# Expert routing of a fused two-block forward pass: the first group's gather in two parts around expert 0's first weight slot, and the first search round reading PSUM

## The diff under test

Three edits, all in both expert stages:

- the gather of group 0 only is cut: blocks 0 to 3 where it was, blocks 4 to 7 behind the last matmul of expert 0's first half, after the signal that frees that half's slot. Groups 1 to 3 keep theirs in one piece;
- the copy of the affinities into `scan_a` goes, and the first MAX8 and MATCH_REPLACE8 read `rank_bank` in PSUM; their result goes to `scan_b`, and from the second round on the buffers alternate as before;
- the memset of `ones` moves ahead of VectorE's wait for the transposes.

```diff
-        def gather_pe(pe, chosen_at):
-            for k in range(KD):
+        def gather_pe(pe, chosen_at, ks=range(KD)):
+            for k in ks:
...
-            gather_pe(pe, lambda t: pick_g[:, t, :])
+            gather_pe(pe, lambda t: pick_g[:, t, :], range(4))
...
                         if half == 0:
                             spent(mm, na)
+                            if first and e == 0:
+                                gather_pe(pe, lambda t: pick_g[:, t, :], range(4, KD))
                         else:
                             mm.then_inc(expert_gu, 1)
...
+            nc.vector.memset(ones, 1.0)
             v.wait_ge(route_pe, s + 2)
-            nc.vector.memset(ones, 1.0)
-            step(v, nc.vector.tensor_copy(scan_a, rank_bank[l][0][0:E, 0:T]))
-            src, dst = scan_a, scan_b
+            src, dst = rank_bank[l][0][0:E, 0:T], scan_b
             for _ in range(CAP // 8):
                 step(v, nc.vector.max(top8, src))
                 step(v, nc.vector.match_replace(dst, top8, src, -1.0))
-                src, dst = dst, src
+                src, dst = dst, (scan_a if dst is scan_b else scan_b)
```

## The computation

```python
def ec_moe(h, w_router, w_gate, w_up, w_down):
    b, s, d = h.shape
    cap = EC_FACTOR * s // N_EXPERTS                      # 32
    aff = jax.nn.softmax(jnp.einsum('bsd,de->bse', h, w_router), axis=-1)
    gates, idx = lax.top_k(aff.transpose(0, 2, 1), cap)
    xs = jax.vmap(lambda hb, ib: hb[ib])(h, idx)
    g = jnp.einsum('becd,edf->becf', xs, w_gate)          # 1024 -> 512
    u = jnp.einsum('becd,edf->becf', xs, w_up)
    y = jnp.einsum('becf,efd->becd', jax.nn.silu(g) * u, w_down)
    y = y * gates[..., None]
    ...
```

## Baseline

| | us |
|---|---|
| median of 3 runs | 1672.04 |
| lowest, highest run | 1664.42, 1673.15 |
| the profiled execution | 1669.61 |
| its span | 1667.5 |
| TensorE matmul busy | 1438.0 (86%) |
| VectorE busy | 922.9 (55%) |
| ScalarE busy | 684.2 (41%) |
| TensorE's mean granted clock | 0.948 of full speed |

### One profiled run, no edit

The page is one execution under the profiler, slowest core; times in us unless marked ns, Lnnn a source line. Parts: engine busy times, 40 slices in busy tenths (PEclk is TensorE's granted clock), DMA queues, the critical chain, the costliest instruction groups (busy, mean ns, idle before and its releaser), DMA issues.

```text
span 1667.5 us, 24874 instructions
## 1 busy us (share of the span) xinstructions
PE 1438.0 (86%) x9548; PEld 1117.0 (67%) x9548; DVE 922.9 (55%) x1759; ACT 684.2 (41%) x1238; POOL 35.3 (2%) x48
## 2 busy tenths in 40 slices
PE   7987866678977656799999689999899998899998
PEld 6865432356654323588887468888788888778886
DVE  5674211157741111666667857666666668766666
ACT  5371110144711001544441445555555446664443
POOL 0000000001000000100000000000000000000000
PEclk9998987998989888899999989999999999999999
DMA  9818999995289999955554224455455453455510
GB/s 390 331 58 347 387 428 428 428 428 217 90 346 402 427 428 428 417 197 202 187 202 163 107 101 167 187 201 201 152 202 201 178 200 128 176 190 202 181 71 26
DMA packets 31614, 408.65 MB, mean 245 GB/s; under 512 B 3456, under 2 KB 5632, under 8 KB 7216
## 3 DMA queue, kind: packets, MB, share of 16 engines
q1 hardware_dynamic: 29088, 404.34, 61.1%
q10 hardware_dynamic: 2448, 3.24, 0.6%
HBM read 406.50 MB, written 1.06 MB: 244 GB/s over the span
## 4 chain that ended last, share of the span: by engine, by line
PE 70%; DMA 15%; DVE 9%; ACT 4%; issue 1%; POOL 1%; DVEq 0%; SPq 0%; POOLq 0%; ACTq 0%
PE bank L1813 20%; DMA ring<-stream 15%; PE bank L1817 10%; PE bank L1845 9%; PE bank L670 5%; PE bank L1851 4%; PE bank L1589 3%; PE bank L1607 3%; PE bank L676 2%; PE bank L611 2%; PE bank L1967 2%; PE bank L638 1%; PE bank L1520 1%; DVE near_both L461 1%; PE bank L2023 1%
## 5 line engine op out<-in xcount | busy, mean ns | idle before, releaser
L529 DVE TENSOR_TENSOR unit_lo<-ring,unit_hi 128x1024 fp32r<-128x1024 f32 x324 | 394.4, 1223 | 253.6 <-ACT unit_hi L524 253.2
L524 ACT ACTIVATE unit_hi<-ring 128x1024 fp32r<-128x1024 f32 x324 | 341.8, 1062 | 376.5 <-PE bank L1817 251.5
L1813 PE MATMUL bank<-near_both,unit_hi 128*128 128x512 f32 x1408 | 360.0, 396 | 3.0 <-DVE near_both L461 2.7
L1813 PEld LDWEIGHTS bank<-near_both,unit_hi 128*128 128x128 f32 x1408 | 256.7, 188 | 61.8 <-DVE near_both L461 4.8
L1817 PEld LDWEIGHTS bank<-near_both,unit_lo 128*128 128x128 f32 x1408 | 187.3, 188 | 16.1
L1817 PE MATMUL bank<-near_both,unit_lo 128*128 128x256 f32 x1408 | 189.7, 277 | 0.0
L1589 PE MATMUL bank<-ring,work 128*32 128x256 f32 x1792 | 121.7, 424 | 55.0 <-DMA ring<-stream 55.0
L1589 PEld LDWEIGHTS bank<-ring,work 128*32 128x32 f32 x1792 | 59.5, 119 | 112.9 <-DMA ring<-stream 71.8
L1845 PE MATMUL bank<-unit_hi,act_hi 128*128 128x512 f32 x336 | 131.3, 391 | 0.0
L1845 PE MATMUL bank<-unit_hi,act_lo 128*128 128x512 f32 x336 | 131.2, 390 | 0.0
L1751 DVE TENSOR_TENSOR work<-work,bank 128x128 f32<-128x128 f32 x32 | 9.2, 288 | 165.4 <-ACT work L1661 165.4
(11 more groups left out here) (312 smaller groups left out, 1909.3 us busy)
## 6 DMA issues: line engine op xcount, KB each, us to landing
ring<-stream SPq DMA_DIRECT2D x180, 2048.0 KB, 12.2
work<-ahead SPq DMA_DIRECT2D x4, 2048.0 KB, 10.1
ahead<-ahead SPq DMA_DIRECT2D x4, 2048.0 KB, 18.0
kept_slot<-ahead SPq DMA_DIRECT2D x2, 2048.0 KB, 23.9
ring<-stream SPq DMA_DIRECT2D x4, 512.0 KB, 7.5
work<-spread ACTq DMA_DIRECT2D x2, 1024.0 KB, 13.5
x<-x_in SPq DMA_DIRECT2D x2, 512.0 KB, 4.5
work<-final_rows ACTq DMA_DIRECT2D x2, 512.0 KB, 7.7
```

The costliest lines, as they stand in the source:

```text
L524: nc.scalar.activation(high_buf(name, u), raw_unit(name, u), ACT.Copy).then_inc(hi_done, 1)
L529: low = nc.vector.tensor_tensor(low_buf(name, u), raw_unit(name, u), high_buf(name, u).bitcast(F32), ALU.subtract)
L1813: nc.tensor.matmul(out[:, :], high[:, k, :], near_both[:, :, KD - 1 - k, :], start=(k == 0), stop=False, skip_group_check=True)
```

## Timing with the edit

| | before | changed |
|---|---|---|
| median, us (20 runs each) | 1670.46 | 1675.86 |
| lowest to highest | 1664.42 to 1673.68 | 1670.41 to 1680.69 |
| profiled execution | 1669.61 | 1675.68 |
| its span | 1667.5 | 1673.6 |

The account below looks back on a forecast made before the run. TensorE's chain to group 0's end, then the weight stream, bound each expert stage. Layer terms +2.35 and +3.67 us sum to +6.0, giving 1675.6 us from the profiled execution or 1678.0 from the median; forecast 1676.5, range 1668 to 1685.

Parts of the forecast that it names:

- The sign: Start of both expert stages: slower by 6.0 us, since routing edits count only when they move group 0's end.
- The first rival: Expert stages: the stream binds from its first refill, so earlier release counts; -1.9 us, 1667.7 us; chance 0.07.
- the dry stretch: DMA ahead of group 1: weight loads run dry, nothing moving from 192.5 to 193.0 us; about 3 us longer in layer 0.
- The search: VectorE's search in routing: gains 0.45 us a layer, between -0.11 and 0.59.
- The term of 0.07 us per PSUM read: In routing's search, the first MAX8 and first MATCH_REPLACE8 each cost 0.07 us more reading PSUM than SBUF.
- The gather: Group 0's gather: every step becomes serial and both evacuations lose their cover; layer 0 takes 11.87 us against 9.07, +2.80.
- the early clock: Layer 1's gather: TensorE's clock comes up in its first stop; 12.02 us to the silu, +1.88 us for the layer.
- the late clock: Layer 1's gather: the clock needs work behind the stop, first half at 1.2 GHz, 3.62 us; +3.67 us for the layer.
- The clock didn't stay down through both stops: Rival, gather in both layers: TensorE's clock stays down through both stops; +14.5 us, 1684.1 us; chance 0.09.
- The evacuations weren't hidden: Rival, gather: both evacuations stay hidden after all, only the search's gain is left; -0.9 us, 1668.7 us; chance 0.02.

Follow-up runs that it names:

- extra_end: The kernel before with sixteen redundant gather matmuls added at the end of group 0 in each layer; 1679.35 us against 1668.43, ratio 1.0053.
- late_release: The kernel before with expert 0's first slot in group 0 freed near the end of its second half, no work added; 1670.81 us against 1668.43, ratio 1.0008.
- split_6_2: The changed kernel with the gather cut after six blocks instead of four; 1675.82 us against 1666.72, ratio 1.0055; measured again, 1672.75 against 1668.84, 1.0030.
- mid_split: The changed kernel with the gather's second part in the middle of expert 0's first half; 1675.05 us against 1666.72, ratio 1.0052.
- later_release: The kernel before with expert 0's first slot in group 0 freed in its down step; 1672.87 us against 1666.72, ratio 1.0037.

## Afterwards

### Why the prediction was right, point by point

- **The sign.** It rested on the step that an edit in routing counts when it moves the end of group 0, and not by when the first slot is freed. Both halves of it were tested, by `extra_end` and by `late_release`. The first rival, the stream bound from its first refill, fell with them, but the step holds with less room than I read: the dry stretch that I measured in layer 0 stood for both layers, and in layer 1 a release 1.7 us later already uses it up, for 0.84 us. What I had said of the refill itself didn't hold as a rule: in the first profile it is issued 7.02 and 7.01 us behind the gather's start, 0.3 and 1.0 us sooner than before (I had 0.48 for layer 0), but in the five late layers at 8.44 to 8.72 us, later than before. And the dry stretch ahead of group 1 grew by about 0.9 us in layer 0 where I had about 3, because the head start went into the gap between the first two refills. Neither changes the 36.7 us from the silu to group 1's first refill, and so neither moved the time.
- **The search.** Forecast 0.45 us a layer, measured 0.66. The term of 0.07 us per PSUM read was taken from a copy and doesn't hold for MAX8 and MATCH_REPLACE8, which take 0.42 and 0.40 us with either source; and MAX8 starts 0.04 us behind the end of the transposes, 0.07 us sooner than the memset did. The Trainium skill (VectorE: DVE Perf Modes, Rules for kernel authors) advises the copy "if you'll do many ops" on the data; the trace shows no added cost for either of the two that read PSUM here (0.42 and 0.40 us), so for them it isn't a matter of how many.
- **The gather.** At the early clock I had 11.87 and 12.02 us, measured 11.91 to 12.23; at the late clock 13.81 in layer 1 (12.02 + 1.79), measured 13.75 to 14.02 there. VectorE's scaling, which I had ending 0.74 us ahead of its next consumer as before, ends 0.38 us ahead of it (161.91 against 162.29), and is still hidden. In layer 0 I took the early clock for sure, because it had come up 3.45 us into the unbroken gather; it comes late in layer 0 as well (13.64, 13.70). Averages over all profiles are 13.18 us for the eight split layers and 9.65 (9.07 to 10.13) for fourteen unsplit ones, 3.53 us a layer. Less the search's 0.66 that is 2 x 2.87 = +5.7 us, against +6.0 forecast and +5.4 us between the medians of 20 runs. That it is so near is in part luck. The two profiled layers before (9.38 us on average) were 0.27 us shorter than the fourteen, the stretch after (12.84 on average) was forecast 0.34 us too short and the search 0.21 us too small, and the three nearly cancel. The one early and one late clock that I took happen to be near the five late layers in eight, which I couldn't know.
- **The forecast's level.** 1676.5 us against a measured median of 1675.86. The three runs shown had their median 1.6 us above that of all 20 runs; to put the forecast between the profiled execution and that median took part of this back.
- **The other rivals.** The clock didn't stay down through both stops: in the kernels cut at four blocks only the first half was ever slow, at +1.7 us, which is +3.4 us where it hits both layers. The evacuations weren't hidden, TensorE waits for both.
- **What I hadn't priced.** That the shift of the stage can move a spell of half clock from a hidden place to the last down step, 1.0 to 1.6 us. It didn't hit the changed kernel (7.93 to 7.95 us in all its profiled layers) but `split_6_2` and `mid_split`, and also `late_release` and `later_release`, whose gather isn't cut (1.93 and 0.79 us in layer 1).

**Open.** `later_release`, `mid_split` and `split_6_2` were each about 3 us slower in their set than their stretches say; the kernel before was at its fastest there (1666.72 us, against 1668.43 to 1670.46 in the others), and `split_6_2` lost its surplus in the next set. Nothing here tells whether that is chance in that set or something outside the expert stages. Code that no edit touches does scatter by more: in the fourteen profiles the first logits matmul starts at 129.61 to 133.95 us, and from the first matmul behind layer 1's expert stage to the end it is 975.5 to 979.7 us. So a difference of 3 us between two single executions says nothing, and `later_release` was profiled in its fastest run (1668.07 us). Why the clock comes up in TensorE's stop in some executions and not in others wasn't settled either; only that it does was seen.

### What to carry to other kernels

When a stage is a serial part and then a part bound by a stream, find out whether the stream runs dry between them. If it does, the earlier release of a buffer in the serial part buys only more time in which the stream stands still, and what counts is when the serial part ends; check the margin in each layer for itself. Look at the next releases too: a head start for one load is lost if the second buffer isn't free when that load ends. And before a long piece of work on one engine is cut to get something out earlier, list what the second piece was covering: here the second part of the gather and the first half of expert 0 hid one evacuation of 1.1 us each, and the cut exposed both.

### What the runs showed of the hardware that I had not expected

- MAX8 and MATCH_REPLACE8 over 16x256 fp32 take 0.42 and 0.40 us whether they read PSUM or SBUF.
- TensorE's clock came up from 1.2 to 2.4 GHz while the engine stood still, 4.2 us into the gather in both layers of the first profile and about 0.4 us after its last matmul there; in five other layers cut at four blocks it didn't come up before 2.9 us or more of the next half were done. In gathers of one piece it came up 3.3 to 5.6 us into them.
- A spell of half clock at the end of a stage costs nothing or 1.6 us, depending on whether it falls on a half that is followed by a wait for the stream or on the down step.
